# Projection, residual, norm and router of a transformer block in one tile loop, on eight cores

## What was changed

p3 and p4 become one stage, `p4`. In round i of its loop TensorE projects tile i, transposes the new residual tile i-2 (`x1T`, f32), and for every four tiles multiplies the router matrix, scaled by the norm's weights (`wrA`, 128 x 20, now the stationary operand), with 512 columns of `x1T`; the 20 x 512 result is turned back (`lg_turn`), and VectorE multiplies each token's row by its `rstd` and adds a constant row (`lconst`). Before, each tile was transposed and scaled at once by a matmul with the diagonal matrix of `rstd` (L1433), affinely mapped on ScalarE and VectorE into `h32`, and `h32` was the stationary operand of 8 matmuls of 20 columns (L1439). `xres` keeps 8 tiles instead of 16 and is refilled in the loop. The replicated row vectors (`rep`) are made by matmuls on a broadcast column, without diagonal matrices from VectorE; in the dispatch they come ahead of the token matmuls. The router's selection runs once over 32 tiles in the dispatch. Of the 24 weight conversions per entry 16 go out during attention, at every second `va` step instead of at each of the first 24, and 8 during the recurrence. Arena and constant edits are left out of the diff, and so is the body of the selection, which is moved with its steps unchanged.

```diff
-                elif kind == "va" and st[1] < 24:
+                elif kind == "va" and st[1] % 2 == 0 and st[1] < 32:
                     pool.wait_ge(*when(PE, "va", b, st[1]))
-                    w_cast(pool, 8 * b + st[1] // 3, st[1] % 3)
+                    i = st[1] // 2
+                    w_cast(pool, 8 * b + i // 3, i % 3)
...
                     four = lambda t: t[:, h * 1024:(h + 1) * 1024].rearrange("p (c j s) -> p c j s", j=2, s=64)
                     gq = EG[dr][:, 8 * h:8 * h + 8, 0:2].rearrange("p c (j o) -> p c j o", o=1).to_broadcast([128, 8, 2, 64])
                     e.tensor_tensor(four(qg[dr]), four(qe[dr]), gq, ALU.mult).then_inc(*done(POOL, "qg", b, g, dr, h))
+                    if h == 1:
+                        i = 16 + 2 * g + dr
+                        w_cast(pool, 8 * b + i // 3, i % 3)
...
+        def rep_pe(pe, tag, col):
+            claim(pe, [6, 7], (DVE, ("rep", tag)))
             for kc in range(8):
...
+                i = pe.e.matmul(PS[3][:, kc * 128:(kc + 1) * 128], col(kc).to_broadcast([128, 128]), ident32[:], start=True, stop=True)
+            i.then_inc(*done(PE, "rep", tag))
+        def rep_dve(dve, tag, dst):
+            dve.wait_ge(*when(PE, "rep", tag))
+            dve.e.tensor_copy(dst[:], PS[3][:]).then_inc(*done(DVE, "rep", tag))
+        def p4_sp(sp, b):
             enter(sp, ("hg", b))
...
+            def x_load(i):
+                if i >= 8:
+                    sp.wait_ge(*when(X1S[i % 8], b, i - 8))
+                    sp.wait_ge(*when(DVE, "hn", b, i - 8))
+                    sp.wait_ge(*when(PE, "tr", b, i - 8, 1))
+                sp.e.dma_start(out=xres[:, i % 8, :], in_=x_d[b, i * 128:(i + 1) * 128, :]).then_inc(*done(XR[i], b))
+            for i in range(8):
+                x_load(i)
+            for i in range(NT + 4):
+                if i < NT:
+                    sp.wait_ge(*when(POOL, "x1", b, 2 * i + 1))
+                    sp.e.dma_start(out=x1_d[b * SEQ + i * 128:b * SEQ + (i + 1) * 128, :], in_=xres[:, i % 8, :]).then_inc(*done(X1S[i % 8], b, i))
+                t = i - 4
+                if 0 <= t and t + 8 < NT:
+                    x_load(t + 8)
+                if 0 <= t:
+                    sp.wait_ge(*when(POOL, "hst", b, t))
+                    sp.e.dma_start(out=h_d[b * SEQ + t * 128:b * SEQ + (t + 1) * 128, :], in_=hst[t % 3][:]).then_inc(*done(HS[t % 3], b, t))
+        def p4_pool(pool, b):
             enter(pool, ("hg", b))
...
+            for i in range(NT + 3):
+                if i < NT:
+                    for nh in range(2):
+                        if nh == 0:
+                            pool.wait_ge(*when(XR[i], b))
+                        pool.wait_ge(*when(DVE, "p3t", b, 2 * i + nh))
+                        xs = xres[:, i % 8, nh * 512:(nh + 1) * 512]
+                        pool.e.tensor_tensor(xs, xs, tmp[(2 * i + nh) % 4][:], ALU.add).then_inc(*done(POOL, "x1", b, 2 * i + nh))
+                t = i - 3
+                if t >= 0:
+                    pool.wait_ge(*when(DVE, "rep", ("sh", b)))
+                    pool.wait_ge(*when(DVE, "hn", b, t))
+                    if t >= 3:
+                        pool.wait_ge(*when(HS[t % 3], b, t - 3))
+                    pool.e.tensor_tensor(hst[t % 3][:], hs32[t % 2][:], shrep[:], ALU.add).then_inc(*done(POOL, "hst", b, t))
+            V.here(POOL, "end", ("p4", b))
+        def p4_pe(pe, b):
             enter(pe, ("hg", b))
...
+            rep_pe(pe, ("ga", b), lambda kc: modT[:, 16 + kc, b:b + 1])
             pe.wait_ge(*when(WO, b))
...
+            for i in range(NT + 5):
+                if i < NT:
+                    for nh in range(2):
+                        r = 2 * (i % 2) + nh
+                        claim(pe, [r], (DVE, ("p3t", b, 2 * i + nh)))
+                        for kc in range(8):
+                            o = pe.e.matmul(bank(r), mixT[:, kc, i * 128:(i + 1) * 128], wo[:, kc, nh * 512:(nh + 1) * 512], start=kc == 0, stop=kc == 7)
+                        o.then_inc(*done(PE, "p3", b, 2 * i + nh))
+                if i == 0:
+                    rep_pe(pe, ("A", b), lambda kc: A_f[:, kc, b:b + 1])
+                if i == 1:
+                    rep_pe(pe, ("sh", b), lambda kc: modT[:, 24 + kc, b:b + 1])
+                if i == 2:
+                    claim(pe, [6], (DVE, ("lconst", b)))
+                    for k in range(8):
+                        o = pe.e.matmul(bank(6)[:, 0:20], modT[:, 24 + k, b:b + 1].to_broadcast([128, 128]), wr32[:, k, :], start=k == 0, stop=k == 7)
+                    o.then_inc(*done(PE, "lconst", b))
+                t = i - 2
+                if 0 <= t < NT:
+                    pe.wait_ge(*when(POOL, "x1", b, 2 * t + 1))
+                    for h in range(2):
+                        claim(pe, [4 + h], (ACT, ("x1T", b, t, h)))
+                        for k in range(4):
+                            o = pe.e.transpose(bank(4 + h)[:, k * 128:(k + 1) * 128], xres[:, t % 8, (4 * h + k) * 128:(4 * h + k + 1) * 128], ident32[:])
+                        o.then_inc(*done(PE, "tr", b, t, h))
+                g = (i - 6) // 4
+                if i >= 6 and i % 4 == 2:
+                    pe.wait_ge(*when(ACT, "x1T", b, 4 * g + 3, 1))
+                    pe.wait_ge(*when(DVE, "wrA", b))
+                    claim(pe, [6], (ACT, ("lgT", b, g)))
+                    for k in range(8):
+                        o = pe.e.matmul(bank(6)[0:20, :], wrA[:, k, :], x1T[g % 2][:, k, :], start=k == 0, stop=k == 7)
+                    o.then_inc(*done(PE, "lgm", b, g))
+                g = (i - 7) // 4
+                if i >= 7 and i % 4 == 3:
+                    lg_turn(pe, b, g)
+            V.here(PE, "end", ("p4", b))
+        def lg_turn(pe, b, g):
+            pe.wait_ge(*when(ACT, "lgT", b, g))
+            claim(pe, [7], (DVE, ("lg", b, g)))
+            for q in range(4):
+                o = pe.e.matmul(bank(7)[:, q * 20:(q + 1) * 20], lgT[g % 2][:, q * 128:(q + 1) * 128], ident32[0:20, 0:20], start=True, stop=True)
+            o.then_inc(*done(PE, "lgt", b, g))
+        def p4_act(act, b):
+            enter(act, ("hg", b))
+            e = act.e
+            for i in range(NT + 4):
+                t = i - 1
+                if 0 <= t < NT:
+                    act.wait_ge(*when(POOL, "x1", b, 2 * t + 1))
+                    if t:
+                        act.wait_ge(*when(ACT, "p4sq", b, t - 1))
+                    e.activation(junk4[:], xres[:, t % 8, :], AF.Square, accum_out=ssq[:, t:t + 1]).then_inc(*done(ACT, "p4sq", b, t))
+                    act.wait_ge(*when(ACT, "p4sq", b, t))
+                    e.activation(rstd[:, t:t + 1], ssq[:, t:t + 1], AF.Sqrt, bias=epsb[:], scale=1.0 / D).then_inc(*done(ACT, "p4sqrt", b, t))
+                t = i - 2
+                if 0 <= t < NT:
+                    g = t // 4
+                    if g >= 2:
+                        act.wait_ge(*when(PE, "lgm", b, g - 2))
+                    for h in range(2):
+                        act.wait_ge(*when(PE, "tr", b, t, h))
+                        e.activation(x1T[g % 2][:, 4 * h:4 * h + 4, (t % 4) * 128:(t % 4 + 1) * 128], bank(4 + h).rearrange("p (k c) -> p k c", c=128), AF.Copy).then_inc(*done(ACT, "x1T", b, t, h))
+                if i >= 6 and i % 4 == 2:
+                    g = (i - 6) // 4
+                    if g >= 2:
+                        act.wait_ge(*when(PE, "lgt", b, g - 2))
+                    act.wait_ge(*when(PE, "lgm", b, g))
+                    e.activation(lgT[g % 2][:], bank(6)[0:20, :], AF.Copy).then_inc(*done(ACT, "lgT", b, g))
+            V.here(ACT, "end", ("p4", b))
+        def p4_dve(dve, b):
             enter(dve, ("hg", b))
...
+            e = dve.e
+            for k in range(8):
+                o = e.tensor_scalar(wrA[:, k, :], wr32[:, k, :], A_f[:, k, b:b + 1], None, ALU.mult)
+                o.then_inc(*(done(DVE, "wrA", b) if k == 7 else done(DVE)))
+            rep_dve(dve, ("ga", b), garep)
+            dve.wait_ge(*when(DVE, "rep", ("ga", b)))
+            def lg_add(g):
+                dve.wait_ge(*when(PE, "lgt", b, g))
+                dve.wait_ge(*when(DVE, "lconst", b))
+                for q in range(4):
+                    t = 4 * g + q
+                    o = e.scalar_tensor_tensor(Lall[:, b * NT + t, :], bank(7)[:, q * 20:(q + 1) * 20], rstd[:, t:t + 1], lconst[:], ALU.mult, ALU.add)
+                    o.then_inc(*(done(DVE, "lg", b, g) if q == 3 else done(DVE)))
+            for i in range(NT + 3):
+                for nh in range(2 if i < NT else 0):
+                    q = 2 * i + nh
+                    dve.wait_ge(*when(PE, "p3", b, q))
+                    if q >= 4:
+                        dve.wait_ge(*when(POOL, "x1", b, q - 4))
+                    e.tensor_tensor(tmp[q % 4][:], bank(2 * (i % 2) + nh), garep[:, nh * 512:(nh + 1) * 512], ALU.mult).then_inc(*done(DVE, "p3t", b, q))
+                if i == 1:
```

(128 more changed lines are left out.)

119 lines of the change are left out of this document (3 added, 116 removed).

## What the kernel has to compute

```python
# x: (16, 2048, 1024) f32; per core 2 entries of 2048 tokens, D = 1024
x = x + ga_a * (jnp.concatenate([na_out, hg_out], axis=-1) @ w_out[l])
h = _rms(x, norm_ffn[l]) * (1.0 + sc_f) + sh_f       # ga_a, sc_f, sh_f, ga_f: one vector per entry
x = x + ga_f * _hier_moe(h, w_grp[l], b_grp[l], w_exp[l], b_exp[l], w1[l], w3[l], w2[l])

def _hier_moe(h, w_grp, b_grp, w_exp, b_exp, w1, w3, w2):
    g_logits = (t @ w_grp + b_grp)                   # 4 groups
    g_sel = jnp.argmax(g_logits, axis=-1)            # and g_w, its softmax probability
    e_logits = (t @ w_exp + b_exp)                   # 4 groups x 4 experts
    e_in = jnp.take_along_axis(e_logits, g_sel, ...) # the 4 experts of the group chosen
    top_v, top_i = lax.top_k(e_in, 2)
    w_top = jax.nn.softmax(top_v, axis=-1) * g_w
    # each token goes through its two experts: (silu(t @ w1) * (t @ w3)) @ w2
```

## Where the time went without the edit

| | before |
|---|---|
| median of 3 runs | 3054.71 us (3028.69 to 3076.47) |
| profiled execution | 3018.2 us, span 3016.6 us (core 3) |
| PE (TensorE) busy | 2128.7 us, 71% |
| DVE (VectorE) busy | 1361.9 us, 45% |
| ACT (ScalarE) busy | 1212.4 us, 40% |
| POOL (GpSimd) busy | 932.8 us, 31% |
| spans of the eight cores | 2942.4 to 3016.6 us |
| granted TensorE clock of the cores | 0.828 to 0.840 |

### Its profile

One profiled execution on the slowest core, in us unless ns is written; L12 is line 12 of the kernel. 1 busy time (PEld: TensorE's weight loads), 2 busy tenths in 40 slices (PEclk: granted clock), 3 DMA queues, 4 the chain that ended last, 5 costly groups with the idle time before them and its releaser, 6 DMA issues.

```text
span 3016.6 us, 35476 instructions; the slowest of 8 cores (2942.4 to 3016.6 us)
## 1 busy us (share of the span) xinstructions
PE 2128.7 (71%) x11645; PEld 1249.5 (41%) x11645; DVE 1361.9 (45%) x2553; ACT 1212.4 (40%) x2065; POOL 932.8 (31%) x742
## 2 busy tenths in 40 slices
PE   7978876786766774797688667587559999997000
PEld 7974322333434574533233333447434444443000
DVE  0023543537575433444353676643462222222777
ACT  0033543657772133544366776313102222222333
POOL 0001211123333421011111333252136555554444
PEclk9999988898887766998798888686669999999555
DMA  4453699911005203449993000340044646544787
GB/s 157 157 146 102 99 141 130 146 26 22 1 11 152 107 32 91 137 62 139 139 139 63 11 12 1 91 168 35 26 158 162 222 172 219 177 167 136 277 303 276
DMA packets 94020, 363.13 MB, mean 120 GB/s; under 512 B 30347, under 2 KB 30987, under 8 KB 79760
## 3 DMA queue, kind: packets, MB, share of 16 engines
q0 software_dynamic: 50720, 179.51, 29.0%
q1 hardware_dynamic: 43120, 181.35, 17.8%
HBM read 559.80 MB, written 133.69 MB: 230 GB/s over the span
## 4 chain that ended last, share of the span: by engine, by line
PE 55%; ACT 13%; DVE 12%; DMA 10%; issue 9%; POOL 0%; another core or an unknown queue 0%; SPq 0%; DVEq 0%; ACTq 0%; POOLq 0%
PE ps L1721 8%; PE ps L678 7%; PE ps L406 5%; PE ps L1728 5%; DMA wqk<-w_qk 4%; PE ps L1382 4%; DMA yab<-ypair 4%; PE ps L1433 3%; PE ps L956 3%; PE ps L1439 3%; PE ps L946 3%; PE ps L719 2%; PE ps L652 2%; PE ps L700 2%; DVE ost L1865 2%
## 5 line engine op out<-in xcount | busy, mean ns | idle before, releaser
L1721 PE MATMUL ps<-W,hTb 128*128 128x512 bf16 x1264 | 307.1, 383 | 16.7 <-DVE hTb L1782 14.4
L678 PE MATMUL ps<-hT,wqk 128*128 128x512 bf16 x1024 | 252.1, 403 | 74.7 <-DMA wqk<-w_qk 64.7
L817 DVE SCALAR_TENSOR_TENSOR P<-ps,bias 128x256 f32<-128x256 f32 (+4 forms) x384 | 199.5, 570 | 78.9 <-PE ps L700 63.6
L1681 POOL DMA_INDIRECT W<-wbf,wid_u x158 | 159.1, 1007 | 228.7 <-PE ps L1721 141.5
L760 ACT ACTIVATE Pt<-P 128x768 bf16<-128x768 f32 (+2 forms) x192 | 163.8, 873 | 112.6 <-DVE P L817 110.8
L946 PE MATMUL ps<-hT,wq 128*128 128x512 bf16 x768 | 194.7, 413 | 14.3 <-ACT sig L1059 8.0
L1771 ACT ACTIVATE yst<-ps 128x512 f32<-128x512 f32 x158 | 93.9, 597 | 250.7 <-PE ps L1728 125.9
L678 PEld LDWEIGHTS ps<-hT,wqk 128*128 128x128 bf16 x1024 | 101.3, 103 | 216.0 <-issue 118.9
L1721 PEld LDWEIGHTS ps<-W,hTb 128*128 128x128 bf16 x1264 | 119.2, 98 | 155.8 <-issue 34.5
L406 PE MATMUL ps<-scT,wst 128*128 128x3 f32 x768 | 164.0, 353 | 17.1 <-DMA wst<-w_mod 17.1
L1728 PE MATMUL ps<-W,uTb 128*128 128x512 bf16 x632 | 162.6, 380 | 16.3 <-issue 12.6
(11 more groups left out here) (265 smaller groups left out, 4432.9 us busy)
## 6 DMA issues: line engine op xcount, KB each, us to landing
wbf<-w POOLq DMA_DIRECT2D x48, 1024.0 KB, 26.0
yab<-ypair SPq DMA_DIRECT2D x32, 1024.0 KB, 6.9
wst<-w_mod SPq DMA_DIRECT2D x12, 2048.0 KB, 8.2
bias<-biasg SPq DMA_DIRECT2D x16, 1408.0 KB, 21.2
xst<-x SPq DMA_DIRECT2D x32, 512.0 KB, 4.6
xres<-x SPq DMA_DIRECT2D x32, 512.0 KB, 13.3
x<-xres SPq DMA_DIRECT2D x32, 512.0 KB, 2.9
xt<-x SPq DMA_DIRECT2D x32, 512.0 KB, 7.7
```

Of the source, the lines that this page charges most:

```text
L678: i = pe.e.matmul(bank(6 + x), wqk[w][:, k, x * 128:(x + 1) * 128], hT[:, k, tsl], start=k == 0, stop=k == 7)
L817: i = e.scalar_tensor_tensor(dst, src, 0.125, bi, ALU.mult, ALU.add)
L1681: pool.e.indirect_dma_start(out=dst[n % NSTR][:], out_offset=None, in_=src, in_offset=bass.IndirectOffsetOnAxis(ap=wid_u[:, n:n + 1], axis ...
L1721: i = pe.e.matmul(bank(b_ + n % 2), hTb[n % 2][:, k, :], W13[n % NSTR][:, base_ + k * 512:base_ + (k + 1) * 512], start=k == 0, stop=k == 7)
```

## Forecast, written ahead of the run

TensorE and its waits were taken to set the pace where the change acts. Gains of 54 and 40 us (entries), 10 us (dispatch) and 40 us (attention weights) sum to 144 us, giving 2910 us, range 2855 to 2970 us.

## Measured

The kernel now needs 9.2% less time.

The changed kernel takes 2802.25 us (median of 4 runs, 2758.56 to 2852.64) against 3065.59 us (median of 4 runs, 3028.69 to 3094.23). The ratio is 0.9076, with a 95% interval of 0.8907 to 0.9246. Both medians are over all runs, in some of which the cores of one die took longer for no reason of the kernel's; the ratio leaves those runs out, and stage lengths are read on cores not so affected. The profiled execution has a span of 2757.0 us on core 3, against 3016.6 us on the same core before.

A forecast was written before the change was run, and what follows sets the result against it.

The forecast's parts named there:

- the price of TensorE's work per tile: Joined loop: 3.5 us projection, 3.8 us for 8 transposes, 1.9 to 3.8 us router product; 9.2 to 11.1 us per tile.
- the f32 row of the stage before: Joined loop: a tile's 8 transposes priced like the earlier f32 matmuls of the same shape, 3.8 us for 8.
- The router product: Joined loop: at most 15 us per four tiles, half if weight loading sets the time; 1.9 to 3.8 us per tile.
- Fill and drain: Joined stage: 14 us beside sixteen tiles, making 161 to 192 us, say 173.
- the relief of the attention weights: Attention: fewer conversions compete with the weights; 40 us gained of the 64.7 us that TensorE waits.
- The terms for the dispatch and the selection: Dispatch loses most of its late row vectors, 10 us; one selection chain of 14 us stays.
- One selection chain: 14 us stays, so the first entry gains 54 us and the second 40 us.
- GpSimd was not to bind: Joined loop: GpSimd needs about 4.9 us per tile, less than TensorE.
- The strongest way to the other side: Joined loop at half clock, 17 us per tile, conversions gain nothing: 3150 us; slower by over 2% had chance 0.02.

## Afterwards

### Why the prediction was wrong

The direction and the places of the gain were right, the size was not: the forecast was 144 us less, 2910 us, and the kernel took 2802.25 us; the profiled spans differ by 259.6 us, 115.6 us more than the forecast. Of these, 93 us lie in the joined stages (the selection counted with them) and 30 us in attention; the rest of the kernel gave back 7 us. The main cause of the measured outcome is the joined stage, 125.0 instead of 227.3 us for the first entry and 124.9 instead of 226.3 us for the second, 203.7 of the 259.6 us together. In it TensorE has almost no gaps and keeps its clock: 0.98 of full while tiles are projected, against 0.64 over the 16 tiles of the norm and router stage before.

The step that failed is the price of TensorE's work per tile, 9.2 to 11.1 us. It took the f32 row of the stage before as it stood, 3.76 us for 8 matmuls of 128 x 128, and over those 3.76 us the granted clock was 0.51. The forecast named the stage's low clock (0.63) but had no term for its rise, and thus carried the cost of the old stage's gaps into a stage that has none. With the joined loop and the old router the same matmuls took 1.95 us: the clock is 1.8 of the 2.7 us by which the transposes were priced too high, and the transpose form, at 1.04 us, is the other 0.9 us. The router product takes 7.04 us per four tiles, 1.8 us per tile, just under its range of 1.9 to 3.8 us. With 3.5 us of projection that is 6.3 us per tile; the 16 tiles took 104 us, 6.5 us each. Fill and drain were put at 14 us and took 21 us, 3.6 us of them in the first row vector and the rest in the last tiles and the last router product, which alone takes 8.9 us, the first 4.2 us of them at a granted clock of 0.55. The stage was forecast at 173 us.

That the clock is a cause, and not just a sign of little work, was shown with the kernel before: with 8 more bf16 matmuls per tile, whose result is thrown away, its norm and router loop took 102.5 us instead of 134 us, and TensorE's clock there rose from 0.64 to 0.93.

What the parts of the new stage are worth depends on which stands first. With the joined loop and the old router form (diagonal matrix, `h32`, 20 columns moving) the stage took 133.5 us, 94 us less than before; the new form then adds 8.5 us. With the new form and the stages apart it took 149.3 us, 78 us less than before; the joining then adds 24.3 us. So the two overlap. Both act on the gaps in which TensorE waited for `h32`, one by filling them and the other by dropping the steps waited for, though with the stages apart TensorE was still idle for a fifth of the second half and had a clock of 0.76 there. The 94 and the 78 us each hold the selection chain, 13.9 us, which left the first entry's stage, and the cheaper row vectors, which no run took apart. In the joined loop, transposes written as plain matmuls cost 10.4 us per entry, and the router matrix as the moving operand 17.6 us more.

The second size that was off is the relief of the attention weights, put at 40 us of the 64.7 us that TensorE waited for them. The wait fell to 4.1 us and the two attention stages lost 69.6 us. With nothing but the 24 conversions put back at their old places, the wait was 69.2 us and the first attention stage 367.6 us, against 362.6 us before and 328.0 us after. The forecast gave no reason for counting on only 40 us; the conversions left in attention held up almost nothing. The stages lost 9 us more than the wait did, and what the 9 us are stays open.

The terms for the dispatch and the selection came out. The dispatch was to lose about 10 us of late row vectors; without the selection, 16.7 us, that it now holds, it took 58.0 us instead of 67.6 us. One selection chain was to stay, at 14 us; over 32 tiles it takes 16.7 us, where one over 16 took 13.9 us. GpSimd was not to bind in the joined loop, and it was busy 78.6 us of the 104 us.

The strongest way to the other side, a joined loop at the half clock with 17 us per tile, didn't come about: with the projection between the f32 groups the clock was 0.98. But a milder form of it exists: while 32 matmuls of 20 columns ran in a row the clock fell from 1.00 to 0.52, and the projection behind them took 6.21 us instead of 3.62 us.

### What to carry to other kernels

A duration read from a stretch at half clock is no price for the same work in a stage where TensorE stays busy: note the granted clock beside each row of TensorE, and compare rows at the same clock. Where one stage has TensorE full and the next leaves it gaps, run them a tile or two apart in one loop; here this paid twice, by the gaps and by the clock. Background transfers that go out beside loads on the critical path should be spread so thin that those loads land in time, and the stage with an idle DMA (0.07 here) is the place for the rest.

### What the runs showed of the hardware

- Added work made a stage faster: 30 us more of bf16 matmuls per entry (16 times 1.89 us) made the stage 32 us shorter.
- An f32 matmul shows as two records in the trace, an f32 transpose as one. 8 of them of 128 x 128 take 1.95 us and 1.04 us at the full clock; at the half clock (0.51 and 0.50 over such groups) they were read at 3.76 us and 1.94 us.
- The clock can fall while TensorE is busy without a gap: over 32 f32 matmuls of 20 columns in a row (64 records) it was 1.00 for 4.26 us and then 0.52. With groups of 8 of them (16 records) between projections it was 0.97 over 116 us.
- VectorE's operation on 1024 f32 columns (`hs`, in the kernel with the stages apart) takes 3.33 us where GpSimd's addition of 2.35 us runs beside it, and 1.28 us where it runs alone; in the joined loop GpSimd's two additions of 1.27 us take 3.48 us where VectorE's operations run beside them. No run was made to isolate this.
